# Whole-expert weight units in the experts' ring, and attention by head pairs with keys in residue order

## The diff under test

A unit of the ring is now one matrix of one expert, 2 MB in one piece (16 KB in a row for each partition), except for the gate and up matrices of the first quad, which stay as they were, and the down matrices of the last quad, which come as column halves of two row chunks (2 KB in a row). TensorE waits for four such units and uses them together; their slots come back four at a time. After the last quad, the first half of the columns is combined before the last unit is used.

Attention now runs in 8 rounds of a head pair and a query tile. Queries, and the keys and values of the two dilated groups, are ordered by residue modulo 4, so that a query tile holds two residue classes and meets only the 128 keys of the same classes; the group with the plain window keeps its 256 keys. A head and tile thus has four blocks of 128 keys. The two heads of a pair alternate in the scores (two row halves of the array) and in the product with the values (two column halves). Each round holds two gate chunks. ScalarE makes a reordered copy of the normed input and writes the turned queries and keys reordered, four copies where there was one; the masks are built by VectorE from integer arithmetic in place of GpSimd's selects. The diff, cut to its core:

```diff
 
 
+def whole(q, j):
+
+    return not (q == 0 and j < 8) and not (q == QUADS - 1 and j >= 8)
+
+
...
+            def load_unit(s, q, j):
+
+                if whole(q, j):
+                    w = (gate_w, up_w, down_w)[j // 4][:, QE * q + j % 4, :, :]
+                    load(s, w, slot(s).rearrange("p (k n) -> p k n", k=KC if j < 8 else 4))
+                elif j < 8:
+                    load(s, expert_unit(j, QE * q), expert_dst(s, j))
+                else:
+                    half, k = (j - 8) // 2, 2 * (j % 2)
+                    for k2 in range(2):
+                        load(s, down_w[:, QE * q:QE * q + QE, k + k2, half * 512:half * 512 + 512],
+                             slot(s).rearrange("p (e k n) -> p e k n", e=QE, k=2)[:, :, k2, :])
...
-                load(s, expert_unit(m % QUNITS, QE * (m // QUNITS)), expert_dst(s, m % QUNITS))
+                load_unit(s, m // QUNITS, m % QUNITS)
...
+            def products_of_four(b, slots):
+
+                w = [w3(s, KC) for s in slots]
+                for k in range(KC):
+                    for e in range(QE):
+                        last = mm(bank[b][e * CAP:(e + 1) * CAP, :], xgT[:, k, e * CAP:(e + 1) * CAP],
+                                  w[e][:, k, :], start=(k == 0), stop=(k == KC - 1))
+                return last
...
-            def combine():
+            def combine(halves=(0, 1)):
 
                 for t in range(NT):
-                    for half in range(2):
+                    for half in halves:
                         last = mm(bank[4 + 2 * t + half][:, :], swT[:, t, :], ysb[:, half * 512:(half + 1) * 512],
...
+            def down_of_four(slots):
+
+                w = [w3(s, 4) for s in slots]
+                for k in range(4):
+                    for half in range(2):
+                        for e in range(QE):
+                            last = mm(bank[2 + half][e * CAP:(e + 1) * CAP, :], hT[:, k, e * CAP:(e + 1) * CAP],
+                                      w[e][:, k, half * 512:(half + 1) * 512], start=(k == 0), stop=(k == 3))
+                return last
+
+            def down_columns(half, k0, s):
+
+                w = expert(s, 2)
+                for k in range(2):
+                    for e in range(QE):
+                        last = mm(bank[2 + half][e * CAP:(e + 1) * CAP, :], hT[:, k0 + k, e * CAP:(e + 1) * CAP],
+                                  w[:, e, k, :], start=(k0 + k == 0), stop=(k0 + k == 3))
+                return last
...
-                for j in range(4):
-                    products(0, j, take_moe(m + j)).then_inc(S("unit_used"), 1)
+                if q:
+                    products_of_four(0, [take_moe(m + e) for e in range(QE)]).then_inc(S("unit_used"), QE)
+                else:
+                    for j in range(4):
+                        products(0, j, take_moe(m + j)).then_inc(S("unit_used"), 1)
                 if q:
                     pe.wait_ge(S("weights_copied"), q)
                     pe.wait_ge(S("y_copied"), 2 * q)
                     combine().then_inc(S("combined"), 1)
                 else:
                     pe.wait_ge(S("flag_set"), 1)
-                for j in range(4):
-                    products(1, j, take_moe(m + 4 + j)).then_inc(S("unit_used"), 1)
+                if q:
+                    products_of_four(1, [take_moe(m + 4 + e) for e in range(QE)]).then_inc(S("unit_used"), QE)
+                else:
+                    for j in range(4):
+                        products(1, j, take_moe(m + 4 + j)).then_inc(S("unit_used"), 1)
...
-                for j in range(4):
-                    down(j, take_moe(m + 8 + j)).then_inc(S("unit_used"), 1)
+                if q + 1 < QUADS:
+                    down_of_four([take_moe(m + 8 + e) for e in range(QE)]).then_inc(S("unit_used"), QE)
+            for j in range(3):
+                down_columns(j // 2, 2 * (j % 2), take_moe(m + 8 + j)).then_inc(S("unit_used"), 1)
             pe.wait_ge(S("weights_copied"), QUADS)
-            pe.wait_ge(S("y_copied"), 2 * QUADS)
-            combine().then_inc(S("combined"), 1)
+            pe.wait_ge(S("y_first"), 1)
+            combine((0,))
+            down_columns(1, 2, take_moe(m + 11)).then_inc(S("unit_used"), 1)
+            pe.wait_ge(S("y_copied"), 2 * QUADS - 1)
+            combine((1,)).then_inc(S("combined"), 1)
...
-                hd, tile = n // 2, 1 - n % 2
-                keys = T if tile else P
-                lo = (hd % 2) * HD
+                j, tile = n // 2, n % 2
                 if n >= 2:
                     pe.wait_ge(S("attn_cols"), n - 1)
-                for g in range(NG):
-                    c = g * 4 + hd // 2
-                    col = g * keys
-                    last = mm(bank[4 + 2 * (n % 2) + col // 512][:, col % 512:col % 512 + keys],
-                              qkT[lo:lo + HD, c, tile * P:(tile + 1) * P], qkT[lo:lo + HD, 12 + c, 0:keys],
-                              start=True, stop=True)
+                col = 0
+                for g, first, keys in key_blocks(tile):
+                    c = g * 4 + j
+                    for hh in range(2):
+                        lo = hh * HD
+                        last = mm(bank[4 + 2 * (n % 2) + hh][:, col:col + keys],
+                                  qkT[lo:lo + HD, c, tile * P:(tile + 1) * P], qkT[lo:lo + HD, 12 + c, first:first + keys],
+                                  start=True, stop=True)
+                    col += keys
                 last.then_inc(S("scores"), 1)
...
-                project_rows(take2(n), tiles, hn2)
+                if n == 7:
+                    pe.wait_ge(S("classed"), 1)
+                project_rows(take2(n), tiles, hn2c if n in (7, 8) else hn2)
...
-            for n in range(2 * AH):
-                hd, tile = n // 2, 1 - n % 2
-                nb = NG * (2 if tile else 1)
+            for n in range(AH):
+                j, tile = n // 2, n % 2
                 gate_chunk()
                 pe.wait_ge(S("probs_scaled"), n + 1)
-                for b in range(nb):
-                    last = tr(bank[2 + b // 4][:, (b % 4) * P:(b % 4 + 1) * P],
-                              sc[n % 2][:, b * P:(b + 1) * P], ident[:, :])
-                last.then_inc(S("probs_turned"), 1)
                 if n == 0:
                     pe.wait_ge(S("ws_ready"), 2)
-                if n + 1 < 2 * AH:
+                if n >= 1:
+                    pe.wait_ge(S("PT_ready"), 2 * n)
+                for hh in range(2):
+                    for b in range(4):
+                        last = tr(bank[2 + hh][:, b * P:(b + 1) * P], sc[n % 2][:, hh, b * P:(b + 1) * P], ident[:, :])
+                last.then_inc(S("probs_turned"), 1)
+                if n + 1 < AH:
                     scores(n + 1)
-                pe.wait_ge(S("PT_ready"), n + 1)
-                for b in range(nb):
-                    g, kt = (b // 2, b % 2) if tile else (b, 0)
-
-                    last = mm(bank[4 + 2 * (n % 2)][(hd % 2) * HD:(hd % 2 + 1) * HD, 0:P],
-                              vv[:, kt, g * 512 + hd * HD:g * 512 + (hd + 1) * HD], PTb[:, b * P:(b + 1) * P],
-                              start=(b == 0), stop=(b == nb - 1))
+                gate_chunk()
+                pe.wait_ge(S("PT_ready"), 2 * n + 2)
+                blocks = [(g, first // P + i) for g, first, keys in key_blocks(tile) for i in range(keys // P)]
+                for b, (g, kt) in enumerate(blocks):
+                    for hh in range(2):
+                        hd = 2 * j + hh
+                        last = mm(bank[4 + 2 * (n % 2)][hh * HD:(hh + 1) * HD, 0:P],
+                                  vv[:, kt, g * 512 + hd * HD:g * 512 + (hd + 1) * HD],
+                                  PTb[:, hh * 512 + b * P:hh * 512 + (b + 1) * P], start=(b == 0), stop=(b == 3))
                 last.then_inc(S("pv"), 1)
...
+                act.wait_ge(S("unit_used"), QUNITS * q + (12 if q + 1 < QUADS else 10))
+                A_(ysb[:, 0:512], bank[2][:, :], ACT.Copy).then_inc(S("y_copied" if q + 1 < QUADS else "y_first"), 1)
...
+            def copy_turned_qk(n, t):
+
+                m = 2 * n + t
+                act.wait_ge(S("qk_turned"), m + 1)
+                for c in range(4):
+                    src = bank[4 + m % 4][:, c * P:(c + 1) * P]
+                    dst = qkT[:, 4 * n + c, t * P:(t + 1) * P]
+                    if n != 3:
+                        src = src.rearrange("p (a r) -> p r a", a=8)
+                        dst = qkT[:, 4 * n + c, :].rearrange("p (c j a) -> p j c a", c=4, j=4)[:, :, :, 8 * t:8 * t + 8]
+                        src = src.rearrange("p (j c) a -> p j c a", j=4)
+                    last = A_(dst, src, ACT.Copy)
+                last.then_inc(S("qk_copied"), 1)
+
```

More of the change, by code:

```diff
@@ L89, in landed_values @@
     for m in range(MOE_UNITS):
-        total[MOE_SLOTS[m % NSLOT]] += 16
+        total[MOE_SLOTS[m % NSLOT]] += 16 if m < MOE_UNITS - 4 else 32
```

(136 more changed lines are left out.)

## What the kernel has to compute

```python
# first block, experts: 32 experts, two chosen for each token
y = (silu(xb @ w_gate[e]) * (xb @ w_up[e])) @ w_down[e]     # 1024 -> 512 -> 1024, times the token's weight
# second block, attention: 8 heads of 64 in each of three groups (window, dilation):
DILATED_GROUPS = ((128, 1), (512, 4), (2048, 16))
for g, (window, dilation) in enumerate(DILATED_GROUPS):
    # query t attends to t - j*dilation, j = 0..window//dilation
    o, lse = dilated_attention(q[g], k[g], v[g], window, dilation)
alpha = softmax(stack(lses), axis=0)        # the three groups are joined by their denominators
attn = sum(alpha * stack(outs))             # equal to one softmax over the keys of all three groups
```

## Where the time went without the edit

| what | value |
|---|---|
| median of 3 runs | 1387.78 us (1386.44 to 1388.54) |
| the profiled execution | 1387.16 us, span 1385.4 us |
| PE busy over the span | 1169.2 us (84%) |
| DVE, ACT busy | 257.3 us (19%), 178.8 us (13%) |
| 350 to 780 us (experts) | DMA share 1.02 to 1.03, 408 to 412 GB/s |
| 600 to 700 us (experts) | PE busy 69.81 us of 100, granted clock 0.72 |
| 1000 to 1100 us (attention) | PE busy 95.69 us of 100, DVE 35.25, ACT 27.36, DMA 83 GB/s, granted clock 1.00 |
| last expert weights landed | 785.63 us |

### Profiler output for the unedited kernel

One profiled execution on the slowest core, in us unless ns is written; L12 is line 12 of the kernel. 1 busy time (PEld: TensorE's weight loads), 2 busy tenths in 40 slices (PEclk: granted clock), 3 DMA queues, 4 the chain that ended last, 5 costly groups with the idle time before them and its releaser, 6 DMA issues.

```text
span 1385.4 us, 12121 instructions
## 1 busy us (share of the span) xinstructions
PE 1169.2 (84%) x5343; PEld 707.6 (51%) x5343; DVE 257.3 (19%) x605; ACT 178.8 (13%) x326; POOL 21.6 (2%) x55
## 2 busy tenths in 40 slices
PE   6989998997955566657666689999999989999997
PEld 2778977845321212213121144444777838888643
DVE  4224354224100000000000131100443311000000
ACT  2223234001100000000000011111322100000000
POOL 1000000000000000000000020000000000000000
PEclk9989999998988988967688689999999999999999
DMA  8632334655999999999999973434311325634200
GB/s 301 224 122 91 122 122 177 235 209 194 410 409 409 409 409 409 409 409 409 409 409 409 400 273 122 169 134 156 117 61 62 122 80 163 197 124 180 92 15 16
DMA packets 119777, 318.31 MB, mean 230 GB/s; under 512 B 8621, under 2 KB 34329, under 8 KB 119721
## 3 DMA queue, kind: packets, MB, share of 16 engines
q1 hardware_dynamic: 111680, 313.53, 59.7%
q10 hardware_dynamic: 8040, 3.96, 1.1%
HBM read 316.43 MB, written 1.05 MB: 229 GB/s over the span
## 4 chain that ended last, share of the span: by engine, by line
PE 66%; DMA 26%; DVE 4%; ACT 2%; issue 1%; ACTq 0%; SPq 0%; POOL 0%; POOLq 0%; DVEq 0%
PE bank L515 13%; PE bank L894 11%; PE bank L506 10%; PE bank L629 9%; DMA ring<-in_w_gate 7%; DMA ring<-in_w_up 7%; DMA arena<-in_w_up 5%; DMA arena<-in_w_gate 4%; PE bank L677 4%; PE bank L798 3%; PE bank L874 2%; PE bank L614 2%; PE bank L668 2%; DMA arena<-in_w_down 2%; PE bank L850 1%; PE bank L705 1%
## 5 line engine op out<-in xcount | busy, mean ns | idle before, releaser
L515 PE MATMUL bank<-ring,arena 128*128 128x512 f32 (+1 forms) x400 | 176.8, 602 | 1.7 <-DMA ring<-in_w_in 0.9
L506 PE MATMUL bank<-arena,ring 128*128 128x256 f32 (+1 forms) x704 | 157.8, 386 | 1.2 <-DVE arena L1282 1.2
L894 PE MATMUL bank<-arena,ring 128*128 128x256 f32 x704 | 155.0, 384 | 0.9 <-DVE arena L1200 0.9
L677 PE MATMUL bank<-ring,arena 128*32 128x512 f32 x576 | 93.8, 785 | 64.4 <-DMA ring<-in_w_up 33.9
L506 PEld LDWEIGHTS bank<-arena,ring 128*128 128x128 f32 x704 | 134.5, 192 | 23.0 <-DVE arena L1282 1.5
L894 PEld LDWEIGHTS bank<-arena,ring 128*128 128x128 f32 x704 | 135.7, 193 | 20.1 <-DVE arena L1200 1.2
L629 PE MATMUL bank<-ring,arena 128*128 128x512 f32 x304 | 131.2, 593 | 6.4 <-DVE arena L1392 5.4
L515 PEld LDWEIGHTS bank<-ring,arena 128*128 128x128 f32 (+1 forms) x400 | 74.6, 188 | 98.3 <-issue 95.8
L677 PE MATMUL bank<-arena 128*32 128x512 f32 x448 | 67.1, 731 | 42.2 <-DMA arena<-in_w_gate 26.0
L629 PEld LDWEIGHTS bank<-ring,arena 128*128 128x128 f32 x304 | 57.5, 190 | 78.8 <-issue 78.8
L677 PEld LDWEIGHTS bank<-ring,arena 128*32 128x32 f32 x576 | 18.2, 127 | 131.7 <-DMA ring<-in_w_up 48.0
(11 more groups left out here) (256 smaller groups left out, 849.1 us busy)
## 6 DMA issues: line engine op xcount, KB each, us to landing
ring<-in_w_in SPq DMA_DIRECT2D x27, 2048.0 KB, 9.1
ring<-in_w_up SPq DMA_DIRECT2D x20, 2048.0 KB, 24.1
ring<-in_w_gate SPq DMA_DIRECT2D x16, 2048.0 KB, 23.9
arena<-in_w_gate SPq DMA_DIRECT2D x16, 2048.0 KB, 23.8
ring<-in_w_down SPq DMA_DIRECT2D x16, 2048.0 KB, 24.2
arena<-in_w_down SPq DMA_DIRECT2D x16, 2048.0 KB, 24.3
arena<-in_w_up SPq DMA_DIRECT2D x12, 2048.0 KB, 24.2
ring<-in_w_ffn_gate SPq DMA_DIRECT2D x11, 1024.0 KB, 5.3
```

Source lines behind the costliest of these rows:

```text
L506: last = mm(b[:, 0:n], w3(s, KC)[:, k, m * P:(m + 1) * P], hn[:, k, lo:lo + n], start=(k == 0), stop=(k == KC - 1))
L515: last = mm(b[0:n, :], hn[:, k, lo:lo + n], w3(s, KC)[:, k, :], start=(k == 0), stop=(k == KC - 1))
L677: last = mm(bank[b][e * CAP:(e + 1) * CAP, :], xgT[:, 2 * j + k, e * CAP:(e + 1) * CAP], w[:, e, k, :], start=(2 * j + k == 0), stop=(2 * ...
L894: last = mm(b[:, q * T:(q + 1) * T], w3(su, 2 * KC)[:, KC * q + k, (c % 2) * P:(c % 2 + 1) * P], hn2[:, k, :], start=(k == 0), stop=(k == ...
```

## Measured

Faster: a run takes 3.4% less time than it did.

The kernel takes 1339.88 us (1338.49 to 1340.30) against 1387.35 us: a ratio of 0.9659, with a 95% interval of 0.9645 to 0.9672, or 47.5 us less. The forecast was 1352 us, between 1341 and 1371; the direction was right and the size was too small, just outside the range.

What follows compares the result with a forecast made beforehand. Full DMA engines were taken to bound the experts to their last landing, TensorE the attention. 1387.8 us less 18.5 (experts) and 17 (attention) gave 1352 us, likely between 1341 and 1371.

Steps and rivals of the forecast that it cites:

- the long rows: Experts' full DMA stretch: 16 KB rows pay the fixed cost once, some 429 GB/s, 4.5% faster, 18 us less.
- The attention's term: Second block's attention: fewer blocks and paired heads take 17 us less if weight loading permits; 5 if nothing overlaps.
- the experts' end: Tail of the experts: combining one half early takes half of 3.69 us away.
- the 2 KB rows of the last four units: End of the experts' stretch: the last four units at 2 KB cost 1.2 us.
- The condition it named: Experts' DMA queue: if it cuts rows into 4 KB pieces, nothing comes of the long rows.
- The feared case: Experts: bunched half-clock work falls behind DMA, some 3.5 us per seven quads, attention gives 5: about 1408 us; slower 0.05.
- pairs of heads would share the array: Attention: narrow products of a head pair overlap, as 16 took the time of 8 full ones at about half clock.
- The values: Attention's product with the values: TensorE time falls from 19.1 to about 11 us.
- the scores: Attention's scores: TensorE time falls from 18.4 to about 11 us.
- the condition that weight loading permits: Attention: the 17 us less holds only if weight loading permits; if nothing overlaps, 5.
- turning: Attention's turning on TensorE: falls from 10.8 to 9.6 us.

## Review

### Why the forecast was too small

**The main cause.** The 47.5 us have two nearly equal main parts, each shown by taking it back alone. With the weight rows cut to 4 KB again, and all else new, the kernel took 1356.95 us instead of 1339.88: the long rows are worth 17.1 us. With the two heads of a pair separated by whole-array work, it took 1357.73 us: this is worth 17.9 us, some 16.6 of them the side-by-side work in the two halves of the array. The other 12.5 us are read from the traces: 4.0 us between the last landing and the second block, 1.5 us at a higher clock at the start of its projections, and some 6.9 us that the attention keeps even with the heads separated (a round of one head pair and one query tile took 12.50 us against 13.36). Those 6.9 us are 4.0 us of waits for copies that went, and, as what is left over, about 2.9 us for eight blocks in place of nine.

Against the forecast sum of 35.5 us less (18.5 for the experts, 17 for the attention), 20.6 us went ahead of the second block and 26.9 us in it. The attention's term is the step that failed; the experts' end adds 2 us to the miss, and the clock 1.5.

**Long rows: right, in mechanism and size.** The forecast took 410 GB/s for 4 KB rows and 387 for 2 KB rows from the trace, split that into about 9.5 ns for each row and a time per byte, and drew the line on to 429 GB/s for 16 KB. Measured: 428 GB/s, and 421 with 8 KB rows, where the line gives 423. It gave 18 us for the long rows, and 17.8 were measured between the stretch's first transfer and the last landing, with 4 KB rows put back; it charged 1.2 us for the 2 KB rows of the last four units, and 1.2 were measured, with 4 KB rows put back there. The condition it named, that the queue might cut the rows up, did not occur: the long rows moved in packets of 16384 B. The Trainium skill, "DMA: Bandwidth & Descriptors", Specifications, gives 435 GB/s as the fabric's ceiling and about 358 GB/s as the HBM limit of one core; this trace agrees with the first. It has the second as half of what a stack gives to two cores; 428 GB/s, held over 300 us by one core that loads alone, lies above that share.

**Units used by fours: no cost, no gain in the stretch.** The feared case was that work in bunches at half clock no longer keeps up with the DMA. It did not happen: the DMA stayed full (share 1.01), and with 4 KB rows, but use by fours, the stretch was 1.3 us longer than the old one (443.2 against 441.9 us), which the 2 KB rows of its last four units account for.

**Attention: the term that was mis-sized.** The forecast gave 17 us; the rounds alone gave 24.6 us, 3.08 us in each of eight. That pairs of heads would share the array was right: it named this as what separates 17 us from 5. Two parts of the term were too small. First, it took less overlap than the array gave. The values were put at 11 us and took 8.2 us on the path (1.02 us a round), the scores at 11 and took 8.6. Eight ninths of the old times, halved, would have been 8.5 and 8.2; the forecast left room above that, on the condition that weight loading permits, and had no row for its size. None was needed: a pair took the time of one head (1.02 us against 2.04 when separated). Second, the term counted busy time only. TensorE had been idle for 4.0 us before the value products in the kernel before, a wait for two copies of the turned probabilities, one behind the other (0.61 and 0.44 us); it was in the row that the forecast cited, and was left out without a reason. On the path, scores and this wait together lost 12.9 us where the forecast had 7.4 for the scores (from 18.4 us, a row that leaves out the first six of their matmuls; all of them take 20.0), the values 10.4 where it had 8.1, and turning 1.4 where it had 1.2.

The wait went. The copies now run side by side, 0.60 and 0.69 us, under 1.08 us of scores; the gate chunk that now also lies between is not needed for it: with both gate chunks moved ahead, the kernel took 1339.18 us, and only its last round, without scores to follow, waited. Whether the chunk would have covered copies one behind the other was not tested. The Trainium skill, "TensorEngine Tiling (Array Packing)", Key Properties, says that different tiles can load weights and multiply in parallel; this trace agrees, with the halving just told, for both row halves (scores, 1.08 against 2.14 us) and column halves (values).

**The end of the experts: half seen.** The forecast took half of the 3.69 us combination out of the tail; 1.7 us went, and came back when the end was done as before (3.69 us again). Not foreseen were another 1.7 us: the last product took 1.97 us instead of 3.69, at a granted clock of 1.00 instead of 0.53, that is at 2.4 GHz instead of about 1.2. In the kernel before, TensorE waited 2.43, 2.02 and 1.48 us for the last three down units, and their products ran at a granted clock of 0.5 to 0.6. In the new kernel the clock rose while the four up matrices were used in one go, TensorE waited 0.99 and 1.57 us for the last two units, and the clock stayed at 1.00. That use by fours is the cause is read from the traces and not shown by itself; with the old end put back but use by fours kept, the 1.97 us stayed, which agrees. About 0.5 us more went behind the combination.

**Clock at the start of the second block.** 1.5 us went in the first 64 matmuls of the projections (29.19 to 27.73 us), which the forecast did not have. They took 27.73 us in five of the six variants of the new kernel as well, but 29.87 us in the one with 8 KB rows, though nothing in this stretch was changed, so this part is not firmly the change's.

### What to carry to other kernels

Where a stretch is bound by full DMA engines, two rates seen at two row lengths give a fixed cost per row, and the line through them can be drawn on: here, from 2 and 4 KB, it held for 8 and 16 KB. Lay the units out so that each partition's row is as long as the slot allows, and check the packet count. Small matmuls that fill only half of the array belong in turns, one half and then the other, matmul by matmul: here one after the other gave away 7.5 us and separation 17.9. Before two landings or ends of different runs are compared, take off when the stretch began in each: here the start moved by a microsecond and hid an effect of 1.2 us. When a term is summed from a row of the profile, take the row's idle time along with its busy time.

### What the runs showed of the hardware that was not expected

The overlap of the two halves does not need strict turns. With all of one head's value matmuls ahead of the other's, 16 took 1.51 us, between 1.02 in turns and 2.04 separated: the time of 12 in a row, as if the last few of the first head and the first few of the second still shared the array. That reading is not shown, and how far the overlap reaches was not measured.

The granted clock at the start of a stretch after idle time varied between kernels with the same work there: 64 matmuls took 27.73 us at 1.00 in six profiled executions and 29.87 us at 0.93 in one. What decided it is open; a difference of 2 us can come from that alone.
